# The MLP of the last four token blocks by Strassen's seven products, with weight sums formed on VectorE

## Chip, cores and metric

One Trainium2 chip; the kernel runs on 8 cores at once, each on its own 4096 tokens (half of one of the four sequences, plus 2048 tokens of context for the attention). The cores exchange nothing during the run. The metric is the device time of the slowest core in microseconds (us).

## What is computed

One hybrid decoder layer. Ahead of the part that matters here, a projection of the normalised input gives pooling features and q, k, v; a pooling mixer and a dilated attention mixer fill a 1024-wide `mixed`. Then, per token:

```python
h = h + jnp.einsum('bse,ed->bsd', mixed, w_out)                    # 1024 x 1024
c = rms_norm(h, mlp_norm_g)
ff = jnp.square(jax.nn.relu(jnp.einsum('bsd,df->bsf', c, w_up)))   # 1024 -> 4096
h = h + jnp.einsum('bsf,fd->bsd', ff, w_down)                      # 4096 -> 1024
```

Products are taken in bf16 with f32 accumulation; h stays in f32.

## The kernel before

The kernel is written by hand with explicit semaphores. A planner (`make_plan`) appends steps to one list; each engine then walks the list and issues its own part of every step, in that order, so the list is at the same time the order of TensorE (PE), VectorE (DVE), ScalarE (ACT), GpSimd (POOL) and of the queue on which SyncE (SP) issues the transfers.

Three stages follow one another: the projections, the attention of the core's eight heads in 400-odd steps, and the rest of the MLP. MLP work is spread between the attention's steps 212 and 386 (`spread(items[:cut], 212, 386)`, about three tiles to a step); what lies behind `cut` runs alone after the attention.

The MLP takes the 4096 tokens in eight blocks of 512. Its unit is the tile: one 128 x 1024 weight tile (256 KB, bf16) against a 1024 x 512 operand, which is eight matmuls of 128x512. A block has 8 "o" tiles (step CO: `w_out`, matmuls at L894, then a DVE addition to the residual h, L1200), one normalisation (CN: a matmul at L900, ACT at L1020 and L1022, then eight DVE multiplications, L1209), 32 "u" tiles (CU: `w_up`, L907; ACT takes the relu out of PSUM, L1027, into one of two buffers `rl`; DVE squares it, L1216) and 32 "d" tiles (CD: `w_down`, L916; each fourth is added to h by DVE, L1221, and stored, L1409). The o tiles of the next block stand between the first d tiles of this one.

The weight tiles come through a ring of NW = 12 buffers (`wring`). Step LW (L1404) loads tile w into buffer w % 12 as soon as tile w - 12 has been multiplied:

```python
w, (what, B, m, q) = k["wt"], k["tile"]
if w >= NW:
    ew.wait_ge(S["wc"], w - NW + 1)
```

While the attention runs, only two PSUM banks are left for the MLP (`P.banks = [b for b in P.banks if b < 2]`); a tile needs its bank's last reader done. On DVE the attention's own work is the multiplication of the exponentials by a bias table (L1176), whose result the attention's next matmuls read. LM (L1384) loads a block's `mixed` (1 MB) into `mixb`; XR (L1390) a block's residual (2 MB).

Two more places are touched. In the projection stage six table loads (step TH, L1328) each have a semaphore of their own (`hk_ld0` to `hk_ld5`), on which ACT's table exponentials (L982, L984) wait one by one. And the eight conversions of `w_down` to bf16 have one semaphore each (`conv_d0` to `conv_d7`).

Of the kernel before, what the change touches and what calls it, by code (L numbers as in the profile page):

```python
# [12 lines left out]
D = 1024  # L13
# [64 lines left out]

# [225 lines left out]
def table_load(P, pw):  # L304
    P.bump("hk_ld%d" % pw, 16)
    P.add("TH", pw=pw)
# [7 lines left out]
def convert(P):  # L314
    n = P.count("conv")
    i, part = n // 8, n % 8
    P.bump("conv_o" if i < 2 else "conv_u" if i < 10 else "conv_d%d" % (i - 10), 16)
    P.add("CONV", i=i, part=part, mm=P.total["mm"], sc=P.total.get("sc", 0))
# [124 lines left out]

def mlp_items():

    items = [("o", 0, m, 0) for m in range(8)] + [("n", 0, 0, 0)] + [("-", 0, 0, 0)] * 8
    for B in range(8):
        items += [("u", B, f, 0) for f in range(32)]
        for gi in range(32):
            items.append(("d", B, gi // 4, gi % 4))  # L450
            if B < 7:
# [8 lines left out]
TILES = [it for it in ITEMS if it[0] in "oud"]  # L460
TILE_AT = {it: w for w, it in enumerate(TILES)}


def load_weight(P):
    w = P.count("lw")
    if w < len(TILES):
        P.bump("wr%d" % (w % NW), 16)
        P.add("LW", wt=w, tile=TILES[w])


def load_mix(P, B):
    P.bump("mix_ld", 16)
    P.add("LM", B=B, stores={n: P.total[n] for n in ("ust0", "ust1", "ust2", "ust3", "yst0", "yst1")},
          free=TILE_AT[("o", B - 1, 7, 0)] + 1 if B else 0)

# [6 lines left out]
def mlp_item(P, it):  # L482
# [14 lines left out]
    if what == "o":  # L497
        bank, use = P.bank()
        P.bump("c_sq")
        P.add("CO", B=B, m=m, wt=w, bank=bank, use=use)  # L500
    elif what == "u":
        bank, use = P.bank()
        P.bump("ff")
        P.add("CU", B=B, f=m, wt=w, u=P.count("u"), bank=bank, use=use, ff_free=TILE_AT[("d", B - 1, 7, 3)] + 1 if B else 0)
        if B < 7 and m == 4:
            load_resid(P, B + 1)
        if B < 7 and m == 28:
# [12 lines left out]
    load_weight(P)  # L520


def make_plan():
# [48 lines left out]
    cut = ITEMS.index(("u", 3, 20, 0))  # L572
# [4 lines left out]
    for t in items[cut:]:  # L577
        t()
# [3 lines left out]
def build():  # L582
# [30 lines left out]
    mixs = nc.dram_tensor("mixs", [8, 128, NOWN], BF16).ap()  # L613

# [93 lines left out]
    assert C.at <= C_END, C.at  # L708

# [59 lines left out]
    def pe(e):  # L769
        ew = Once(e)  # L770
        ew.wait_ge(S["eps"], 5)
        for k in P.steps:
# [136 lines left out]
            elif kind == "CD":  # L909
# [4 lines left out]
                for j in range(8):  # L914
                    ew.wait_ge(S["ff"], 32 * k["B"] + 8 * q + j + 1)
                    t = e.matmul(bank(k["bank"]), lhsT=wring[k["wt"] % NW][:, j, :], rhs=ffT[:, 8 * q + j, :],  # L916
                                 start=q + j == 0, stop=q == 3 and j == 7)
                t.then_inc(S["wc"], 1)

    def act(e):  # L920
# [13 lines left out]
        for k in P.steps:  # L934
# [36 lines left out]
            elif kind == "TM":  # L971
                pw, hg = k["pw"], k["hg"]
                p, wh = pw // 2, pw % 2
                ew.wait_ge(S["hk_ld%d" % pw], 16)
# [48 lines left out]
            elif kind == "CU":  # L1023
# [3 lines left out]
                e.activation(out=rl[k["u"] % 2], in_=bank(k["bank"]), func=AF.Relu).then_inc(S["mb%d" % k["bank"]], 1)  # L1027

# [16 lines left out]
    def dve(e):  # L1045
# [9 lines left out]
        for k in P.steps:  # L1055
# [161 lines left out]
            elif kind == "CD":  # L1217
                if k["q"] == 3:
                    h = hT[k["B"] % 2][:, k["m"], :]
                    ew.wait_ge(S["wc"], k["wt"] + 1)  # L1220
                    e.tensor_tensor(out=h, in0=bank(k["bank"]), in1=h, op=ALU.add).then_inc(S["mb%d" % k["bank"]], 1)  # L1221

    def pool(e):
        ew = Once(e)
        e.dma_start(out=hvt, in_=c_hv).then_inc(S["hvc"], 16)
        for k in P.steps:
# [32 lines left out]
            elif kind == "WB":  # L1259
# [15 lines left out]
                e.tensor_tensor(out=d, in0=a, in1=c, op=ALU.add).then_inc(S["w_b"], 1)  # L1275
            elif kind == "CONV":
# [8 lines left out]
                else:  # L1285
                    e.dma_start(out=wdn_bf[i - 10, rows], in_=w_down[i - 10, rows]).then_inc(S["conv_d%d" % (i - 10)], 16)

    def sp(e):
# [7 lines left out]
        for k in P.steps:  # L1296
# [26 lines left out]
            elif kind == "TH":  # L1323
# [4 lines left out]
                e.dma_start(out=hk[pw].rearrange("p q h -> p (q h)"), in_=bass.AP(fd.tensor, (pw * 256 + 1) * 8, [[8, 128], [1, 1024]])).then_inc(S["hk_ld%d" % pw], 16)  # L1328
# [50 lines left out]
            elif kind == "LM":  # L1379
                for n, v in k["stores"].items():  # L1380
                    ew.wait_ge(S[n], v)
                if k["free"]:
                    ew.wait_ge(S["wc"], k["free"])
                e.dma_start(out=mixb, in_=mixs[:, :, k["B"] * 512:(k["B"] + 1) * 512].rearrange("k p t -> p k t")).then_inc(S["mix_ld"], 16)  # L1384
# [6 lines left out]
            elif kind == "LW":  # L1391
# [3 lines left out]
                if what == "o":  # L1395
# [68 lines left out]
```

## Time and profile before

| | us |
|---|---|
| timed, median of 3 runs (slowest core) | 1687.45 (1687.01 to 1688.84) |
| the profiled execution, its span (core 7, the slowest) | 1701.3 |
| the same execution, median span of cores 0 to 3, of cores 4 to 7 | 1678.4, 1692.7 |
| PE busy on core 7 | 1555.7 (91%) |
| DVE, ACT, POOL busy | 817.6 (48%), 696.8 (41%), 207.5 (12%) |
| share of PE in the chain that ended last | 81% (DMA 10%, DVE 3%, ACT 2%) |

The profiled execution is 13.9 us longer than the median of the timed runs, with the same program. The profile shows the slowest core; PE's clock was granted at 0.960 of full speed over its whole span. The stages on core 7: the projections until about 400 us, attention with MLP tiles between from 620 to 1123 us, and only MLP from there to the end.

### The profile page before, as it was taken

Reading aid. Unit: us, or ns where it says so; the run is one execution under the profiler, and the core shown is the slowest. Engines: PE = TensorE matmul, PEld = TensorE weight load, DVE = VectorE, ACT = ScalarE, POOL = GpSimd, SP = SyncE. Lnnn points to the kernel's source line nnn. Section 1 sums busy time; section 2 is a strip of 40 time slices with the busy share of each in tenths; the row PEclk is TensorE's granted clock in tenths of the full one; section 3 lists DMA queues with packets and bytes.
Section 4 is the critical chain, followed back from the end, with each engine's and each line's share of the span. In section 5 each row is a group of like instructions: output and inputs, shape, how many; then the busy total and the mean of one; then the engine's idle time right before and its main releaser. Section 6 shows DMA issues by size and latency. Waiting matters only on the chain.

```text
span 1701.3 us, 32107 instructions; the slowest of 8 cores (1668.9 to 1701.3 us)
## 1 busy us (share of the span) xinstructions
PE 1555.7 (91%) x10256; PEld 806.8 (47%) x10256; DVE 817.6 (48%) x1329; ACT 696.8 (41%) x1197; POOL 207.5 (12%) x272
## 2 busy tenths in 40 slices
PE   4999799798766789899899999999999999999999
PEld 1444344346665544455454555544444444444444
DVE  2376677577766556245433544452332333333320
ACT  2766776568866445234422543341131221221220
POOL 1336365453111000000000000000000000000000
PEclk8999899899888789899999999999999999999999
DMA  8799789966899646557645764666766756766553
GB/s 167 164 212 155 153 161 166 212 142 124 196 220 207 173 157 205 165 162 236 204 149 152 239 193 143 192 186 173 230 177 176 229 178 182 222 176 184 170 160 117
DMA packets 171584, 306.59 MB, mean 180 GB/s; under 512 B 38624, under 2 KB 76640, under 8 KB 166816
## 3 DMA queue, kind: packets, MB, share of 16 engines
q1 hardware_dynamic: 161104, 272.61, 55.1%
q0 software_dynamic: 9024, 31.62, 13.6%
q8 instruction: 91, 1.49, 0.3%
q10 hardware_dynamic: 1296, 0.31, 0.1%
q14 instruction: 69, 0.57, 0.1%
HBM read 290.93 MB, written 64.01 MB: 209 GB/s over the span
## 4 chain that ended last, share of the span: by engine, by line
PE 81%; DMA 10%; DVE 3%; issue 3%; ACT 2%; SPq 1%; POOL 0%; DVEq 0%; ACTq 0%; POOLq 0%
PE ps L916 26%; PE ps L907 25%; PE ps L806 12%; PE ps L894 7%; PE ps L844 5%; DMA ksc<-arena 3%; DMA arena<-vsc 2%; PE ps L873 2%; PE ps L882 2%; DMA arena<-xT 2%; PE ps L885 1%; DMA mixs<-arena 1%; DMA arena<-mixs 1%; PE ps L812 1%; DVE arena L1176 1%
## 5 line engine op out<-in xcount | busy, mean ns | idle before, releaser
L916 PE MATMUL ps<-arena 128*128 128x512 bf16 x2048 | 459.7, 381 | 0.0
L907 PE MATMUL ps<-arena 128*128 128x512 bf16 x2048 | 451.2, 380 | 0.0
L916 PEld LDWEIGHTS ps<-arena 128*128 128x128 bf16 x2048 | 199.9, 98 | 235.2 <-issue 4.3
L907 PEld LDWEIGHTS ps<-arena 128*128 128x128 bf16 x2048 | 199.1, 98 | 232.9 <-issue 3.2
L806 PE MATMUL ps<-arena 128*128 128x512 bf16 (+1 forms) x1280 | 292.3, 380 | 1.5 <-DVE arena L1063 1.5
L1216 DVE TENSOR_TENSOR arena<-arena 128x512 bf16<-128x512 f32 x256 | 176.8, 693 | 242.0 <-ACT arena L1027 242.0
L1027 ACT ACTIVATE arena<-ps 128x512 f32<-128x512 f32 x256 | 153.0, 598 | 340.5 <-PE ps L907 321.2
L993 ACT ACTIVATE arena<-ps 128x512 bf16<-128x512 f32 x384 | 203.0, 610 | 131.8 <-PE ps L844 90.6
L1176 DVE TENSOR_TENSOR arena<-arena 128x512 bf16<-128x512 bf16 x384 | 161.3, 429 | 121.2 <-ACT arena L993 84.7
L806 PEld LDWEIGHTS ps<-arena 128*128 128x128 bf16 x1280 | 124.6, 99 | 151.6 <-issue 11.3
L1015 ACT ACTIVATE arena<-arena 128x512 f32<-128x512 f32 x64 | 40.4, 631 | 258.8 <-DVE arena L1200 225.5
L844 PE MATMUL ps<-arena 128*128 128x128 bf16 x1536 | 134.2, 234 | 11.3 <-ACT arena L993 7.2
L894 PE MATMUL ps<-arena 128*128 128x512 bf16 x512 | 125.3, 391 | 20.6 <-DMA arena<-mixs 19.8
L1200 DVE TENSOR_TENSOR arena<-ps,arena 128x512 f32<-128x512 f32 x64 | 44.2, 691 | 176.4 <-PE ps L894 176.2
L1221 DVE TENSOR_TENSOR arena<-ps,arena 128x512 f32<-128x512 f32 x64 | 44.1, 689 | 149.9 <-PE ps L916 149.9
L844 PEld LDWEIGHTS ps<-arena 128*128 128x128 bf16 x1536 | 107.3, 123 | 15.6 <-issue 14.7
L894 PEld LDWEIGHTS ps<-arena 128*128 128x128 bf16 x512 | 50.4, 100 | 82.9 <-issue 28.1
L882 PE MATMUL ps<-arena 128*128 128x64 bf16 x1024 | 47.6, 201 | 36.2 <-DMA arena<-vsc 27.2
L1115 DVE TENSOR_TENSOR arena<-ps,arena 128x512 f32<-128x512 f32 x80 | 66.7, 837 | 26.9 <-PE ps L806 25.7
L958 ACT ACTIVATE arena<-arena 128x512 bf16<-128x512 f32 x80 | 49.7, 622 | 70.4 <-DVE arena L1115 70.3
L1257 POOL TENSOR_TENSOR arena<-arena 128x512 bf16<-128x512 f32 x48 | 65.7, 1370 | 86.3 <-ACT arena L966 74.7
L964 ACT ACTIVATE arena<-ps,small 128x512 f32<-128x512 f32 x80 | 54.6, 682 | 27.6 <-PE ps L812 27.5
(71 smaller groups left out, 1034.3 us busy)
## 6 DMA issues: line engine op xcount, KB each, us to landing
arena<-wup_bf SPq DMA_DIRECT2D x256, 256.0 KB, 3.3
arena<-wdn_bf SPq DMA_DIRECT2D x256, 256.0 KB, 3.0
arena<-xT SPq DMA_DIRECT2D x8, 2048.0 KB, 9.8
arena<-wo_bf SPq DMA_DIRECT2D x64, 256.0 KB, 3.2
out<-arena SPq DMA_DIRECT2D x64, 256.0 KB, 2.1
arena<-vsc SPq DMA_DIRECT2D x72, 192.0 KB, 6.2
arena<-vsc SPq DMA_DIRECT2D x16, 768.0 KB, 8.6
arena<-xT POOLq DMA_DIRECT2D x22, 512.0 KB, 11.8
```

Source lines behind the costliest of these rows:

```text
L806: t = e.matmul(o, lhsT=lhsT, rhs=rhs, start=kt == 0, stop=kt == 7)
L844: t = e.matmul(o, lhsT=lhsT, rhs=rhs, start=True, stop=True)
L882: t = e.matmul(o, lhsT=lhsT, rhs=x[:, :, par, :], start=first, stop=False, skip_group_check=True)
L894: t = e.matmul(bank(k["bank"]), lhsT=wring[k["wt"] % NW][:, j, :], rhs=mixb[:, j, :], start=j == 0, stop=j == 7)
L907: t = e.matmul(bank(k["bank"]), lhsT=wring[k["wt"] % NW][:, j, :], rhs=cT[:, j, :], start=j == 0, stop=j == 7)
L916: t = e.matmul(bank(k["bank"]), lhsT=wring[k["wt"] % NW][:, j, :], rhs=ffT[:, 8 * q + j, :], start=q + j == 0, stop=q == 3 and j == 7)
L993: e.activation(out=PTr[i % 4], in_=bank(b), func=AF.Exp).then_inc(S["mb%d" % b], 1)
L1027: e.activation(out=rl[k["u"] % 2], in_=bank(k["bank"]), func=AF.Relu).then_inc(S["mb%d" % k["bank"]], 1)
L1115: e.tensor_tensor(out=o, in0=x, in1=y, op=ALU.mult).then_inc(S["mb%d" % bk], 1)
L1176: e.tensor_tensor(out=PT[i % 4].rearrange("p (a b) -> p a b", a=2), in0=PTr[i % 4].rearrange("p (a b) -> p a b", a=2), in1=bass.AP(tab.ten ...
L1216: e.tensor_tensor(out=ffT[:, k["f"], :], in0=r, in1=r, op=ALU.mult).then_inc(S["ff"], 1)
L1257: e.tensor_tensor(out=zs[z % 5].rearrange("p (a r) -> p r a", r=4), in0=r4(raw[z % 4]), in1=r4(rsqk[z % 2]), op=ALU.mult).then_inc(S["z_mu ...
```

## The change

The first four blocks (`NSTD = 4`) stay as they were, in another order of tiles. Blocks 4 to 7 are taken in two pairs of 1024 tokens (`NPAIR = 2`), and each product of a pair is split 2 x 2 (weights in halves of both dimensions, the tokens of the two blocks side by side) and formed by Strassen's seven quarter products in place of eight. Up: 16 groups a pair, each a step MA (16 matmuls, four products) and a step MB (12 matmuls, three products), where a group of the same outputs took 32 matmuls before. Down: seven products of four steps MD of 16 matmuls each, 448 a pair in place of 512.

The products need sums of weights: five sums of 128x512 for each of 32 units. They are formed on VectorE (step WS, 5 x 32 operations, L1733 of the new file) from the ring tiles of blocks 0 to 2 at the time when these tiles are there anyway, into one buffer `wsum` of 640 KB (the first 2560 columns of `mixb`), and stored by SP to DRAM (`wus`, `wds`), from where the pairs load them as their weights. `up_order` and `down_order` move the tiles whose halves belong together next to one another. A ring tile that a sum still needs is not replaced until the sum is formed.

The normalised operands of a pair's blocks, the operand sums (CC, RC) and the combination of the products (MA, MB, MD) are VectorE's too; the out-projection of blocks 4 and 5 stands between the d tiles of block 3 (`TAIL`), that of blocks 6 and 7 inside the up groups of the first pair ("mx", `OUT_TILES`). Their h and normalised blocks go through DRAM (`hs`, `cs`). Two `mixed` loads (LX, 1 MB each) and two residual loads (HX, 2 MB each) for blocks 4 and 5 stand directly behind the attention. The `cut` moves up by eight places in the order of block 3's up tiles. The six `hk_ld` semaphores become one, as do the eight `conv_d`.

```diff
 def table_load(P, pw):
-    P.bump("hk_ld%d" % pw, 16)
+    P.bump("hk_ld", 16)
...
+NPAIR = 2
+NSTD = 8 - 2 * NPAIR
+UP_SUMS = ((0, 1, 2, 3, 4, 5), (6, 7, 8, 9, 10), (11, 12, 13, 14, 15), ())
+DOWN_SUMS = ((0,), (1,), (2, 3), ())
...
+def next_weights(P, w):
+
+    last = SUM_LAST.get(w, w)
+    if last > w:
+        P.held.setdefault(last, []).append(w)
+    else:
+        for x in P.held.pop(w, []) + [w]:
+            load_tile(P, x + NW)
...
+def weight_sums(P, w):
+
+    for n, (what, i, part, tiles) in enumerate(SUMS):
+        if tiles[-1] == w:
+            P.bump("ws_add", 5)
+            P.bump("ws_st", 16)
+            P.add("WS", n=n, what=what, i=i, part=part, tiles=tiles, mix_free=P.last_o)
...
-    cut = ITEMS.index(("u", 3, 20, 0))
+    cut = ITEMS.index(("u", 3, 12, 0))
...
     P.banks += [2, 3]
-    for t in items[cut:]:
-        t()
+    x_mix(P, X0)
+    x_resid(P, X0)
+    x_mix(P, X0 + 1)
+    x_resid(P, X0 + 1)
...
+    for it in SITEMS:
+        s_item(P, it)
...
+            elif kind == "WS":
...
+                if k["n"]:
+                    ew.wait_ge(S["ws_st"], 16 * k["n"])
...
+                for i, (x, y, op) in enumerate(((a11, a12, ALU.add), (a21, a22, ALU.add), (a11, a22, ALU.add),
+                                                (a21, a11, ALU.subtract), (a12, a22, ALU.subtract))):
+                    e.tensor_tensor(out=wsum[:, i, :], in0=x, in1=y, op=op).then_inc(S["ws_add"], 1)
...
+            elif kind == "WS":
+                ew.wait_ge(S["ws_add"], 5 * k["n"] + 5)
...
+                e.dma_start(out=dst, in_=wsum).then_inc(S["ws_st"], 16)
...
+            elif kind == "LX":
...
+                if p == 0:
+                    ew.wait_ge(S["wc"], TILE_AT[("o", NSTD - 1, 7, 0)] + 1)
+                    ew.wait_ge(S["ws_st"], k["sums"])
+                    for n in ("pv", "o_ln", "o_cp", "y_mul"):
+                        ew.wait_ge(S[n], P.total[n])
```

Over the whole program 256 matmuls of 128x512 fewer are issued: L894, L907 and L916 had 4608 of them; the lines that take their place have 4352.

**DVE, from the last d tiles of block 0 to the first squares of block 1.** L1176 is the attention's table multiplication, L1221 the addition of a finished d tile, L1216 the square of a u tile. Before:

```order
L1176 TENSOR_TENSOR arena<-arena 128x512 [waits mb2,pv]
L1176 TENSOR_TENSOR arena<-arena 128x512 [waits mb3,pv]
L1176 TENSOR_TENSOR arena<-arena 128x512 [waits mb2,pv]
L1176 TENSOR_TENSOR arena<-arena 128x512 [waits mb3,pv]
L1221 TENSOR_TENSOR arena<-ps,arena 128x512 [waits wc]
L1216 TENSOR_TENSOR arena<-arena 128x512 [waits mb0]
L1216 TENSOR_TENSOR arena<-arena 128x512 [waits mb1]
L1176 TENSOR_TENSOR arena<-arena 128x512 [waits mb2,pv]
L1176 TENSOR_TENSOR arena<-arena 128x512 [waits mb3,pv]
L1216 TENSOR_TENSOR arena<-arena 128x512 [waits mb0]
L1216 TENSOR_TENSOR arena<-arena 128x512 [waits mb1]
```

and with the change (L1673, L1718 and L1713 are the same three; L1733 is a weight sum, `wr` semaphores its ring tiles, `ws_st` the store of the sum before):

```order
L1673 TENSOR_TENSOR arena<-arena 128x512 [waits mb2,pv]
L1673 TENSOR_TENSOR arena<-arena 128x512 [waits mb3,pv]
L1733 TENSOR_TENSOR arena<-arena 128x512 [waits wr0,wr2,wr4,wr6,ws_st]
L1733 TENSOR_TENSOR arena<-arena 128x512 x4
L1733 TENSOR_TENSOR arena<-arena 128x512 [waits ws_st]
L1733 TENSOR_TENSOR arena<-arena 128x512 x4
L1718 TENSOR_TENSOR arena<-ps,arena 128x512 [waits wc]
L1733 TENSOR_TENSOR arena<-arena 128x512 [waits wr1,wr3,wr5,wr7,ws_st]
L1733 TENSOR_TENSOR arena<-arena 128x512 x4
L1733 TENSOR_TENSOR arena<-arena 128x512 [waits ws_st]
L1733 TENSOR_TENSOR arena<-arena 128x512 x4
L1673 TENSOR_TENSOR arena<-arena 128x512 [waits mb2,pv]
```

Between two multiplications of the attention stand now four sums of five operations each, and each of the four waits for a store.

**SP, at the end of the attention.** L1372 stores an attention output of 128 KB into `mixs`, L1404 loads a ring tile, L1384 a block's `mixed`. Before:

```order
L1372 DMA mixs<-arena 128x512 [waits y_mul]
L1404 DMA arena<-wup_bf 128x1024 [waits wc] x8
L1372 DMA mixs<-arena 128x512 [waits y_mul] x2
L1404 DMA arena<-wdn_bf 128x1024 [waits wc]
L1404 DMA arena<-wo_bf 128x1024 [waits wc]
L1404 DMA arena<-wdn_bf 128x1024 [waits wc] x2
L1404 DMA arena<-wo_bf 128x1024 [waits wc]
L1404 DMA arena<-wdn_bf 128x1024 [waits wc] x2
L1404 DMA arena<-wo_bf 128x1024 [waits wc]
L1384 DMA arena<-mixs 128x8x512 [waits yst0,yst1]
```

and with the change (L1989, L2025 the stores and ring tiles; L2073 is LX, L2082 HX):

```order
L2025 DMA arena<-wup_bf 128x1024 [waits wc] x4
L2025 DMA arena<-wdn_bf 128x1024 [waits wc]
L2025 DMA arena<-wo_bf 128x1024 [waits wc]
L2025 DMA arena<-wdn_bf 128x1024 [waits wc]
L2025 DMA arena<-wo_bf 128x1024 [waits wc]
L1989 DMA mixs<-arena 128x512 [waits y_mul] x2
L2073 DMA arena<-mixs 128x8x512 [waits yst0,yst1,ws_st,pv,o_ln,o_cp]
L2082 DMA arena<-xT 128x4096
L2073 DMA arena<-mixs 128x8x512
L2082 DMA arena<-xT 128x4096
L2025 DMA arena<-wdn_bf 128x1024 [waits wc]
L2025 DMA arena<-wo_bf 128x1024 [waits wc]
```

Four large loads stand now behind the last two stores and ahead of the next ring tiles, and the first of them waits for those stores (`yst0`, `yst1`).

**ACT, in the projection stage, at the first table exponentials.** L944, L958, L964 and L966 belong to the normalisations of the projection; L982 is a table exponential. Before:

```order
L966 ACTIVATE arena<-arena 128x512 [waits mb7]
L944 ACTIVATE arena<-arena 128x1024
L958 ACTIVATE arena<-arena 128x512 [waits mb4]
L982 ACTIVATE arena<-arena 128x4x4x8 [waits hk_ld0]
L982 ACTIVATE arena<-arena 128x4x4x8 x3
L944 ACTIVATE arena<-arena 128x1024
L970 ACTIVATE arena<-ps,small 128x512 [waits u_mm]
```

and with the change:

```order
L1414 ACTIVATE arena<-arena 128x512 [waits mb7]
L1392 ACTIVATE arena<-arena 128x1024
L1406 ACTIVATE arena<-arena 128x512 [waits mb4]
L1430 ACTIVATE arena<-arena 128x4x4x8 [waits hk_ld]
L1430 ACTIVATE arena<-arena 128x4x4x8 x3
L1392 ACTIVATE arena<-arena 128x1024
L1418 ACTIVATE arena<-ps,small 128x512 [waits u_mm]
```

The order is the same; the wait at the first exponential is now for all six table loads (`hk_ld`), and the later waits for `hk_ld1` to `hk_ld5` are gone.

## Rows read from the trace of the kernel before

**Rows 1.** Spans and clocks of the cores (us, mean granted TensorE clock), core 7.

```profile
core 7: 1701.3 us, clock 0.960
```

**Rows 2.** Busy time of each engine, 1140 to 1640 us; columns as in its head.

```profile
core 7: us, PE busy (x) PEld busy (x) DVE busy (x) ACT busy (x) POOL busy (x), PEclk, DMA share, GB/s
1140.00:1640.00 500.00, 500.00 (x2318) 226.69 (x2317) 171.58 (x254) 102.51 (x169) 0.00 (x0) 1.00 0.64 190
```

**Rows 3.** PE's timeline in a step of the attention (start us, us).

```profile
702.25 1.89 PE L894 MATMUL ps<-arena 128*128 128x512 bf16 x8
703.97 3.62 PE L916 MATMUL ps<-arena 128*128 128x512 bf16 x16
708.41 1.89 PE L894 MATMUL ps<-arena 128*128 128x512 bf16 x8
```

**Rows 4.** The chain that ended last, one piece of it (start us, us).

```profile
750.56 5.18 PE ps L916 x24
```

**Rows 5.** Groups of instructions (busy us, mean ns | idle before, releaser).

```profile
L1216 DVE TENSOR_TENSOR arena<-arena 128x512 bf16<-128x512 f32 x256 | 176.8, 693 | 242.0 <-ACT arena L1027 242.0
L1027 ACT ACTIVATE arena<-ps 128x512 f32<-128x512 f32 x256 | 153.0, 598 | 340.5 <-PE ps L907 321.2
...
L1176 DVE TENSOR_TENSOR arena<-arena 128x512 bf16<-128x512 bf16 x384 | 161.3, 429 | 121.2 <-ACT arena L993 84.7
...
L1221 DVE TENSOR_TENSOR arena<-ps,arena 128x512 f32<-128x512 f32 x64 | 44.1, 689 | 149.9 <-PE ps L916 149.9
```

**Rows 6.** DVE's timeline at a normalisation during the attention.

```profile
749.61 5.39 DVE L1209 SCALAR_TENSOR_TENSOR arena<-arena,small 128x512 bf16<-128x512 f32 x8 [2.19 <-ACT arena L1022]
...
756.12 0.74 DVE L1176 TENSOR_TENSOR arena<-arena 128x512 bf16<-128x512 bf16 x2
```

**Rows 7.** DMA issues, 620 to 1130 us (KB each, median us to landing).

```profile
arena<-wup_bf SPq DMA_DIRECT2D x112, 256.0 KB, 3.7
...
arena<-xT SPq DMA_DIRECT2D x4, 2048.0 KB, 9.8
...
out<-arena SPq DMA_DIRECT2D x24, 256.0 KB, 2.1
...
arena<-mixs SPq DMA_DIRECT2D x3, 1024.0 KB, 6.0
```

**Rows 8.** Stores of 128 KB at L1315, 40 to 60 us.

```profile
DMA to landing us min/median/max: 1.7/1.7/2.2
```

**Rows 9.** A ring load (L1404) issued 1 us after a residual load.

```profile
L1404 SPq DMA_DIRECT2D arena<-wup_bf x1: 320/320/320, 1222.1 to 1222.1; - x1
...
DMA to landing us min/median/max: 8.5/8.5/8.5
```

**Rows 10.** PE's timeline, then SP's, at the end of the attention.

```profile
1123.19 13.11 PE L907 MATMUL ps<-arena 128*128 128x512 bf16 x60
...
1127.33 1.45 SPq L1372 DMA_DIRECT2D mixs<-arena  x2
```

**Rows 11.** The sixth table load (L1328): its issue, its landing.

```profile
L1328 SPq DMA_DIRECT2D arena<-fd x1: 4300/4300/4300, 151.4 to 151.4; - x1
...
DMA to landing us min/median/max: 29.3/29.3/29.3
```

**Rows 12.** The table exponentials (L982): ns of one, first and last start.

```profile
L982 ACT ACTIVATE arena<-arena x32: 402/416/428, 158.8 to 201.6; 128x128 bf16<-128x128 f32 x32
```

**Rows 13.** ACT's timeline, then PE's, around that place.

```profile
166.03 0.63 ACT L966 ACTIVATE arena<-arena 128x512 f32<-128x512 f32 x1
179.22 0.63 ACT L958 ACTIVATE arena<-arena 128x512 bf16<-128x512 f32 x1 [12.56 <-DVE arena L1115]
...
163.75 0.38 PE L812 MATMUL ps<-arena,bones 128*128 128x512 bf16 x1 [0.47 <-ACT arena L958]
...
180.10 0.59 PE L812 MATMUL ps<-arena,bones 128*128 128x512 bf16 x1 [10.80 <-ACT arena L958]
```

**Rows 14.** Busy time of the engines in a stretch behind a PE stall.

```profile
842.20:848.00 5.80, 5.77 (x34) 3.20 (x35) 0.69 (x1) 1.25 (x3) 0.00 (x0) 0.50 0.59 206
```

More of the change, by code:

```diff
@@ L459, with sum_list @@
+TAIL[22] = [("cc", 0, 0, 0), ("cc", 0, 1, 0)]
+TAIL[23] = [("cc", 0, 2, 0), ("cc", 0, 3, 0), ("hx", X0 + 3, 0, 0)]
+TAIL[24] = [("cc", 0, 4, 0)]
 ITEMS = mlp_items()
-TILES = [it for it in ITEMS if it[0] in "oud"]
+TILES = [it for it in ITEMS if it[0] in "oudx"]
 TILE_AT = {it: w for w, it in enumerate(TILES)}
-def load_weight(P):
-    w = P.count("lw")
+UP_AT = {(B, f): i for B in range(NSTD) for i, f in enumerate(up_order(B))}
+def sum_list():
+    sums = []
+    for what, B, m, q in TILES:
+        w = TILE_AT[what, B, m, q]
+        if what == "u" and m >= 16 and m - 16 in UP_SUMS[B]:
+            sums.append(("u", m - 16, 0, (w - 1, w)))
+        if what == "d" and m >= 4 and m - 4 in DOWN_SUMS[B] and q >= 2:
+            sums += [("d", m - 4, 2 * (q - 2) + h, (w - 6, w - 4, w - 2, w)) for h in range(2)]
+    return sums
@@ new lines, with strassen_items @@
+READS_BEFORE = [sum(len(DOWN_READS[q]) for q in DOWN_PRODUCTS[:i]) * 4 for i in range(8)]
+LAST_READ = {3: "12", 4: "21", 1: "22", 7: "11"}
+C_PRODUCTS = (1, 3, 4, 6, 7)
+OPERANDS = {1: ("11", "22", 1), 3: ("12", "22", -1), 4: ("21", "11", -1), 6: ("11", "12", 1), 7: ("21", "22", 1)}
+def strassen_items():
+    out = []
+    for p in range(NPAIR):
+        more = p + 1 < NPAIR
+        tiles = [(X0 + 2 * p + 2 + t, m) for t in range(2) for m in range(8)] if more else []
+        for g in range(16):
+            out.append(("MA", p, g, 0))
+            n = OUT_TILES[g] if more else 0
+            if n:
+                out.append(("mx",) + tiles.pop(0) + (0,))
+            out.append(("MB", p, g, 0))
+            if n == 2:
+                out.append(("mx",) + tiles.pop(0) + (0,))
+            if more:
+                for t, at in ((0, 5), (1, 11)):
+                    X = X0 + 2 * p + 2 + t
+                    if g == at:
+                        out.append(("xn", X, 0, 0))
+                    if at < g <= at + 4:
+                        out += [("xc", X, 2 * (g - at - 1), 0), ("xc", X, 2 * (g - at - 1) + 1, 0)]
+        assert not tiles
+        for k in range(7):
+            for j in range(4):
+                out.append(("MD", p, k, j))
+    return out
@@ L500, in mlp_item @@
         P.add("CO", B=B, m=m, wt=w, bank=bank, use=use)
+        P.last_o = w + 1
     elif what == "u":
@@ new lines, in hx_load, with x_mix @@
+def hx_load(P, p, t):
+    X = X0 + 2 * p + t
+    P.bump("xr_ld%d" % t, 16)
+    P.hx_val["h", X] = P.total["xr_ld%d" % t]
+    last = min(X + 2, 7 - (7 - X) % 2)
+    P.add("HL", X=X, t=t, p=p, stored=P.total.get("hs_st%d" % t, 0), c=8 * last + 8,
+          outs={"st%d" % (8 * t + m): P.total["st%d" % (8 * t + m)] for m in range(8)} if p else {})
+def x_mix(P, X):
+    if X < X0 or X >= 8:
+        return
+    t, p = (X - X0) % 2, (X - X0) // 2
+    P.mx_val[X] = P.bump(("mix_ld", "mx_ld1")[t], 16) + 16
+    P.add("LX", X=X, t=t, p=p, stores={n: P.total[n] for n in ("ust0", "ust1", "ust2", "ust3", "yst0", "yst1")},
+          sums=P.total.get("ws_st", 0))
```

592 lines of the change are left out of this document (575 added, 17 removed).

## The prediction

> **What bounds the kernel now.** I read the clocks of the cores first: core 7 is the slowest, 1701.3 us at a granted clock of 0.960 [rows 1], so that the 13.9 us over the timed median are the profiled execution's own. The sum below is made against 1701.3 and carried to the timed runs by taking 13.9 off at the end. Then the busy time by stretches: from 1140 to 1640 us PE is busy 500.00 of 500.00 us at a full clock, while DVE works 171.58 and ACT 102.51 [rows 2]. Behind the attention the kernel is nothing but matmuls back to back, so each matmul taken out there is worth its whole issue time. The timeline of the attention shows a step of it: the o tile starts at 702.25, the next one at 708.41, and three tiles (one L894, two L916) lie between [rows 3], 6.16 us or 2.05 a tile with the attention's own matmuls. PE sets the pace there too. The chain gives the price of one matmul: 24 in 5.18 us, 0.216 each [rows 4].
>
> **What the change removes.** 256 matmuls of 128x512, all in the pairs: 256 x 0.216 = **-55.3 us**. This holds if VectorE and ACT keep up. An up group of 28 matmuls lasts 6.04 us. It asks seven DVE operations at about 0.69 (additions from PSUM cost 0.689, squares 0.693 [rows 5]), 4.9 us, and seven of ACT at 0.598, 4.2 us. A product of the down part lasts 64 x 0.216 = 13.8 us and asks up to eight additions and four operand sums, at most 8 x 0.69 + 4 x 1.3 = 10.7. Both lie beside PE's work. What does not: the first group waits for the last addition of block 3, the pairs change twice, and in groups 12 to 15 of the first pair two normalisation products a group (0.67 each, 5.39 for eight [rows 6]) lift DVE to 6.2 and, where each waits for the one before, to about 6.8 against 6.04. **+5** (2 to 12).
>
> **The weight sums.** Five DVE operations follow each other, 0.33 apart (two in 0.74 where one takes 0.43 [rows 5, 6]): 4 x 0.33 + 0.43 = 1.75 us. The 128x512 sums read other buffers than they write and no wait stands between them, so I take the spacing and not five durations. The Trainium skill, "VectorE: DVE Perf Modes", section "The DRAIN you can't avoid", says that after each VectorE operation the next does not start until the pipe is empty, and adds that one that isn't held starts earlier; by the first half the five would take 2.15 us and the dense places some 28 x 0.4 = 11 us more. The two operations in 0.74 us speak against that here.
>
> The dear part is that there is one buffer. Each sum waits until the store of the one before has landed, and DVE does everything in program order: squares, additions and the attention's multiplications queue behind that wait. No store of 640 KB is in the trace. 128 KB land in 1.7 us [rows 8], 256 KB in 2.1 [rows 7], 0.4 for each further 128 KB, so 640 KB in 3.3; with 0.2 for hand-over I take W = 3.5. It is nearest to these two, being a store from SBUF on the same queue. Ends: 2.1 (W = 2.3), should size not matter, and the 6.0 of a 1 MB load [rows 7], W = 6.2.
>
> One sum costs 1.75 + W = 5.25 us at least from start to start, while two tiles, after which an up sum falls due, take 4.1. PE can run ahead of DVE by two banks and two relu buffers, about 3.5 us. By places:
> - Block 0's six up sums: 5 x (5.25 - 4.1) - 3.5 = 2.3, and one store stands behind a 2 MB residual load, +4: **6**.
> - Four down sums of block 0 and five up sums of block 1 in one run: 9 x 1.75 + 8 x 3.5 + 1.45 (two squares before PE moves on) = 45.2 us, against 16 tiles x 2.04 = 32.6: 12.6, and +3 for stores behind loads: **15.5**. The same run follows in block 1 to 2: **15.5**.
> - Eight down sums at the end of block 2, begun some 7 us late because block 3's normalisation stands ahead: 7 + 8 x 1.75 + 7 x 3.5 + 1.45 = 47, against 14 tiles, 28.6: **18.4**.
>
> Together **+55**. With W = 2.3 it is about 0 + 6 + 6 + 10 = 22; with 6.2, 20 + 37 + 37 + 37 = 131. Nothing hides these once the slack of 3.5 us is used up: DVE's operations wait for PE and ACT before [rows 5], and now PE would wait for DVE.
>
> **The loads at the attention's end.** Behind the last table product SP stores two outputs at 1127.33, 4.1 us after the last attention matmul group gives way to pure u tiles at 1123.19 [rows 10]. LX then waits for these stores (3.4 us or so beside loads; 1.7 alone [rows 8]), and LX, HX, LX, HX bring 6 MB ahead of the next ring tile. The queue is first in, first out as far as rows show: a ring load issued 1 us after a 2 MB load landed in 8.5 us [rows 9] where 3.7 is usual [rows 7]. 2 MB take about 7 us of stream (9.8 less the start-up of a small one), 6 MB 20 to 22. So the next tile lands 29 to 30 us after 1123.19, while the ring's 12 tiles last 12 x 1.73 = 20.7. **+9** (5 to 14).
>
> **The merged table semaphore.** ACT begins its exponentials at 158.8 [rows 12] when the first of six loads is there; the sixth is issued at 151.4 and lands 29.3 later, at 180.7 [rows 11]. With one semaphore ACT stands from 158.8 to 180.7. It idles anyway between 166.7 and 179.2 [rows 13], so only its work of 158.8 to 166.7 slips, and PE loses what it does from 163.75 on (about 5.5 us) and restarts some 5 us later than the 180.10 of [rows 13]. At most 11; the projection has idle places that win some back: **+7** (0 to 11).
>
> **The clock.** Behind a stall of PE the trace grants 0.50 (1.2 GHz) for 5.8 us [rows 14], which costs about 2 to 3 us each time. Three or so such stalls are new: **+6** (2 to 10).
>
> Other edits go at nothing: merged `conv_d` (conversions end long before the first d tile), the x tiles, and the added h and operand traffic (DMA share 0.64 [rows 2]; hidden behind 6 ring slots of 512 KB; without this cover 2 MB would cost some 7 us each).
>
> **Sum:** -55.3 + 5 + 55.4 + 9 + 7 + 6 = +27. 1701.3 + 27 = 1728.4; less 13.9, **1715 us** timed.
>
> **Rivals.**
> 1. *The stores land fast (faster).* If 640 KB land in 2.1 us like 256 KB, W = 2.3, the sums cost 22 and the clock 4: -55.3 + 5 + 22 + 9 + 7 + 4 = -8, 1680 us; with the three other terms at their low ends (2, 5, 0) and 2 for the clock, -24, 1664. It decides where the sums cost 28, a landing of 2.4 us; with the other terms low, near 3.0. For it: the queue is lightly loaded while ring tiles are held, and the store has long rows. Against it: loads of 256 KB land in 3.7 us in that stretch [rows 7]. Chance 0.27.
> 2. *The stores land behind the loads.* SP's queue holds ring loads all the time; a landing of 5 us gives 15 + 29 + 29 + 30 = 103 for the sums, +48 on the forecast, 1762. Against it: outputs of 256 KB land in 2.1 us on the same queue [rows 7]. Chance 0.12.
> 3. *VectorE bounds the up groups.* If the seven dependent operations of a group, each waiting for the one before, take about 0.8 with the waits and the operand reads, plus ACT's hand-overs, 6.9 instead of 4.9, each of 32 groups is 0.86 longer: +28, 1743. For it: three chained additions stand on one accumulator in a step. Against it: two groups' buffers alternate. Chance 0.08.
> 4. *No change within what can be told* (0.2%, about 3.4 us, is what a measurement of this kernel separates): 0.05.
>
> That the change does not do what it says is excluded by its count of matmuls, 256 fewer. The forecast itself keeps 0.48.
>
> **Numbers.** Faster 0.27; same 0.05; slower 0.48 + 0.12 + 0.08 = 0.68. The forecast's own range is 1698 to 1740, from W of 3.0 to 4.2 and half the bounds of the other terms. To hold 8 in 10 the range takes in most of rival 1 (to 1662) and all but the upper half of rival 2: 1662 to 1762.
>
> **What would show it.** Right: the weight sums in groups of five with idle time ahead of the first, released by the store; their landing near 3.3 us; PE idle, released by DVE, between block 0's first u tiles and block 3's, some 55 us more than before; a gap of about 9 us some 21 us after the attention; ACT idle at the first exponential until all tables are there; the pairs with PE full and 55 us shorter. Wrong: PE busy through the sums (the stores then land within 2.4 us, or PE has more slack than 3.5 us), or up groups longer than 6.1 us.

## The result and the profile after

The changed kernel took 1775.76 us (median of 4 runs, 1758.07 to 1781.28), the kernel before 1688.14 in the same comparison: ratio 1.0493, 95% interval 1.044 to 1.0547; 88 us lie between the medians. The forecast had the sign, not the size: 1715, and a range that ended at 1762. In some executions the cores of one die run at a lower clock and take several per cent longer; the times and ratios of kernels here leave those executions out.

The profiled execution spans 1777.3 us on core 0, the slowest. Its first lines:

```profile
span 1777.3 us, 32169 instructions; the slowest of 8 cores (1728.3 to 1777.3 us)
## 1 busy us (share of the span) xinstructions
PE 1526.8 (86%) x10000; PEld 782.6 (44%) x10000; DVE 1003.5 (56%) x1663; ACT 737.8 (42%) x1293; POOL 245.1 (14%) x300
```

PE has 256 instructions fewer and is busy 29 us less, yet the span is longer: its share fell from 91% to 86%.

To find where, I took the same four events from each trace, as the start of a VectorE instruction on each of the 8 cores, and the median of the cores: the first addition of an o tile (L1200 before, L1697 now), the first square of block 0 and of block 3 (L1216, L1713), the last addition of a finished d tile of block 3 (L1221, L1718), and the end. This table, of times between these events in us, one execution each, carries most of what follows:

| | to the first o tile | block 0's first u tile to block 3's | to the end of block 3 | from there to the end |
|---|---|---|---|---|
| before | 567.9 | 470.8 | 127.6 | 488.0 |
| the change | 580.1 | 563.4 | 152.7 | 426.0 |
| sums left out (e1) | 595.4 | 469.2 | 158.5 | 433.4 |
| additions only (e2) | 582.4 | 476.6 | 154.7 | 435.3 |
| six table semaphores (e3) | 560.7 | 569.2 | 154.2 | 428.2 |
| loads split (e4) | 593.6 | 561.3 | 146.9 | 427.8 |
| residual load late (e5) | 587.5 | 556.8 | 155.5 | 432.1 |
| ring of eight (e6) | 585.7 | 529.9 | 152.8 | 427.9 |
| sums spread (e7) | 585.7 | 548.1 | 173.0 | 431.8 |
| all four (e8) | 564.6 | 533.5 | 156.0 | 431.9 |
| residual load early (e9) | 573.4 | 519.3 | 155.4 | 431.2 |
| GpSimd's queue (e10) | 570.9 | 517.0 | 155.6 | 430.5 |
| o tiles late (e12) | 561.7 | 491.8 | 156.9 | 430.5 |

(Between the first o tile and block 0's first u tile lie 31 to 33 us in all of them.) The change gained 62 us in the last column, of which 13.8 are the eight o tiles (8 x 8 x 0.216) that it does ahead of block 3's end instead of behind it. It lost 92.6 where the weight sums are formed.

In that stretch, core 0 after the change, and core 7 before it (busy time of each engine, as [rows 2]):

```profile
623.20:1190.20 567.00, 473.08 (x3335) 246.36 (x3333) 265.81 (x531) 173.68 (x311) 0.00 (x0) 0.93 0.63 189
```

```profile
613.50:1085.90 472.40, 452.13 (x3316) 241.29 (x3315) 218.13 (x376) 175.06 (x312) 0.00 (x0) 0.97 0.61 186
```

PE stands idle 93.9 us (567.00 - 473.08) against 20.3 before, 74 us more. The nearly equal number of matmuls also keeps it busy 21 us longer, at a mean granted clock of 0.93 against 0.97. Who PE waits for in that stretch (us in total, times, longest):

```profile
PE ps L1256 <- ACT arena L1475: 46.6, 11, 9.2
PE ps L1243 <- DMA arena<-mixs: 17.9, 3, 11.2
PE ps L1265 <- DMA arena<-wdn_bf: 15.2, 2, 8.9
PE ps L1256 <- DVE arena L1718: 7.3, 3, 3.2
```

The largest line names ACT, which is only the messenger. The relu of a u tile (L1475) needs one of two buffers that VectorE's square empties, and VectorE stands at a weight sum (VectorE's timeline, then one line of ACT's; idle before and releaser in brackets):

```profile
631.85 1.77 DVE L1733 TENSOR_TENSOR arena<-arena 128x512 bf16<-128x512 bf16 x5 [1.67 <-DMA wus<-arena]
633.53 0.75 DVE L1673 TENSOR_TENSOR arena<-arena 128x512 bf16<-128x512 bf16 x2
634.20 1.29 DVE L1713 TENSOR_TENSOR arena<-arena 128x512 bf16<-128x512 f32 x2
637.29 1.77 DVE L1733 TENSOR_TENSOR arena<-arena 128x512 bf16<-128x512 bf16 x5 [1.81 <-DMA wus<-arena]
...
651.33 1.77 DVE L1733 TENSOR_TENSOR arena<-arena 128x512 bf16<-128x512 bf16 x5 [10.39 <-DMA wus<-arena]
...
653.79 1.20 ACT L1475 ACTIVATE arena<-ps 128x512 f32<-128x512 f32 x2 [10.88 <-DVE arena L1713]
```

From sum to sum it is 5.44 us (631.85 to 637.29), close to the 5.25 forecast; five additions take 1.77. (By the first half of the rule of the Trainium skill, "VectorE: DVE Perf Modes", section "The DRAIN you can't avoid", they would take 2.15; the measurement stands by the second half, that an operation that isn't held starts earlier.) The sum after that comes 14 us later, because a 2 MB residual load was issued 2.5 us ahead of the store. PE shows what that costs:

```profile
641.75 3.62 PE L1256 MATMUL ps<-arena 128*128 128x512 bf16 x16
654.53 3.57 PE L1256 MATMUL ps<-arena 128*128 128x512 bf16 x8 [9.16 <-ACT arena L1475]
```

9.16 us idle, and then eight matmuls in 3.57 us where sixteen took 3.62: the half clock [rows 14]. The landings of all 32 stores (min, median, max), and VectorE's idle time for them, from the line of the store and that of the sum:

```profile
DMA to landing us min/median/max: 3.1/4.0/12.1
```

```profile
  DMA wds<-arena: 57.5, 14
  DMA wus<-arena: 49.5, 13
```

27 waits, 107 us. The experiments separate this from the smaller losses.

PE's second wait, for a block's `mixed`, is not new. In the kernel before it is most of the 20.3 idle us of that stretch:

```profile
PE ps L894 <- DMA arena<-mixs: 13.4, 2, 9.0
```

LM also waits for the landing of the attention's last output stores (`yst0`, `yst1`), and that is what it waits for here: after the change the store issued at 695.11 landed at 703.60, LM followed at 703.77, and PE stood 11.2 us. A store of 128 KB that took 1.7 us alone [rows 8] took 8.5 behind nine loads issued in the 9 us ahead of it.

### The profile page after: what moved, and what is told of

Read it like the earlier page. It is cut to its first block, busy times and chain, and to the rows that moved or that the text cites. A ratio compares the mean times of both kernels' runs of the same rounds, so it can differ in the third digit from the quotient of the medians.

```text
span 1777.3 us, 32169 instructions; the slowest of 8 cores (1728.3 to 1777.3 us)
## 1 busy us (share of the span) xinstructions
PE 1526.8 (86%) x10000; PEld 782.6 (44%) x10000; DVE 1003.5 (56%) x1663; ACT 737.8 (42%) x1293; POOL 245.1 (14%) x300
## 4 chain that ended last, share of the span: by engine, by line
PE 64%; DMA 20%; DVE 6%; issue 4%; ACT 3%; SPq 2%; DVEq 0%; POOL 0%; ACTq 0%; POOLq 0%
PE ps L1155 11%; PE ps L1364 11%; PE ps L1331 9%; PE ps L1265 9%; PE ps L1256 7%; PE ps L1193 4%; PE ps L1243 3%; DMA wds<-arena 3%; PE ps L1288 3%; DMA wus<-arena 3%; DMA arena<-mixs 2%; DVE arena L1733 2%; DMA mixs<-arena 2%; DMA arena<-vsc 2%; DMA arena<-xT 1%
## 5 line engine op out<-in xcount | busy, mean ns | idle before, releaser
L1256 PE MATMUL ps<-arena 128*128 128x512 bf16 x1024 | 245.7, 397 | 59.4 <-ACT arena L1475 52.1
L1265 PE MATMUL ps<-arena 128*128 128x512 bf16 x1024 | 238.9, 386 | 19.5 <-DMA arena<-wdn_bf 19.5
L1673 DVE TENSOR_TENSOR arena<-arena 128x512 bf16<-128x512 bf16 x384 | 159.0, 429 | 119.9 <-ACT arena L1441 87.6
L1331 PE MATMUL ps<-arena 128*128 128x512 bf16 x896 | 197.3, 379 | 3.7 <-DVE arena L1823 1.0
L1364 PE MATMUL ps<-arena 128*128 128x512 bf16 x896 | 193.7, 379 | 0.0
L1155 PEld LDWEIGHTS ps<-arena 128*128 128x128 bf16 x1280 | 124.7, 99 | 151.7 <-issue 12.6
L1256 PEld LDWEIGHTS ps<-arena 128*128 128x128 bf16 x1024 | 101.0, 101 | 184.6 <-issue 85.8
L1475 ACT ACTIVATE arena<-ps 128x512 f32<-128x512 f32 x128 | 76.5, 598 | 205.7 <-DVE arena L1713 124.2
L1265 PEld LDWEIGHTS ps<-arena 128*128 128x128 bf16 x1024 | 100.0, 99 | 137.6 <-issue 29.0
L1193 PE MATMUL ps<-arena 128*128 128x128 bf16 x1536 | 133.3, 233 | 13.9 <-ACT arena L1441 7.7
L1331 PEld LDWEIGHTS ps<-arena 128*128 128x128 bf16 x896 | 87.2, 98 | 111.1 <-issue 8.3
L1364 PEld LDWEIGHTS ps<-arena 128*128 128x128 bf16 x896 | 87.7, 98 | 105.7
L1713 DVE TENSOR_TENSOR arena<-arena 128x512 bf16<-128x512 f32 x128 | 86.8, 693 | 60.5 <-ACT arena L1475 60.4
L1733 DVE TENSOR_TENSOR arena<-arena 128x512 bf16<-128x512 bf16 x160 | 56.5, 420 | 106.9 <-DMA wds<-arena 57.5
L1193 PEld LDWEIGHTS ps<-arena 128*128 128x128 bf16 x1536 | 106.2, 123 | 18.9 <-issue 17.8
L1885 POOL TENSOR_TENSOR arena<-arena 128x512 f32<-128x512 f32 x4 | 5.1, 1270 | 765.6 <-ACT arena L1483 765.6
L1243 PE MATMUL ps<-arena 128*128 128x512 bf16 x256 | 65.4, 405 | 23.8 <-DMA arena<-mixs 23.8
L1823 DVE TENSOR_TENSOR arena<-ps,arena 128x512 f32<-128x512 f32 x72 | 48.1, 687 | 64.4 <-PE ps L1364 64.4
L1612 DVE TENSOR_TENSOR arena<-ps,arena 128x512 f32<-128x512 f32 x80 | 66.8, 838 | 24.9 <-PE ps L1155 23.7
```

Source lines behind the costliest of these rows:

```text
L1155: t = e.matmul(o, lhsT=lhsT, rhs=rhs, start=kt == 0, stop=kt == 7)
L1193: t = e.matmul(o, lhsT=lhsT, rhs=rhs, start=True, stop=True)
L1331: t = e.matmul(bank(bk), lhsT=mring[r][:, 512 * i + 128 * j:512 * i + 128 * j + 128], rhs=cop[y][:, j, :], start=kind == "MA" and j == 0, ...
L1364: t = e.matmul(bank(bk), lhsT=mring[r][:, 128 * i:128 * i + 128], rhs=rhs, start=kk != 6 and i == 0, stop=i == 15, skip_group_check=True)
L1673: e.tensor_tensor(out=PT[i % 4].rearrange("p (a b) -> p a b", a=2), in0=PTr[i % 4].rearrange("p (a b) -> p a b", a=2), in1=bass.AP(tab.ten ...
L1713: e.tensor_tensor(out=ffT[:, k["f"], :], in0=r, in1=r, op=ALU.mult).then_inc(S["ff"], 1)
```

## The experiments

All ratios are to the kernel before on the same chip. The median of that was 1698.9 us beside e1 to e4, 1703.7 beside e5 to e8, 1702.9 beside e9 to e11 and 1688.4 beside e12, so an expectation in us is held against the result by its ratio to the 1688.14 from which it was worked out.

**e1, no sums, and e2, no stores.** What the sums cost in all, and what of it is waiting. In e1:

```diff
-SUMS = sum_list()
+SUMS = []
```

In e2 the sums stay, their stores and the waits for them go, and a sum waits for the additions of the one before alone:

```diff
-                if k["n"]:
-                    ew.wait_ge(S["ws_st"], 16 * k["n"])
+                ew.wait_ge(S["ws_add"], 5 * k["n"])
...
-                e.dma_start(out=dst, in_=wsum).then_inc(S["ws_st"], 16)
```

> Leaves out the weight sums: no VectorE additions for them, no stores, no held ring tiles; the pairs read plain weights of the same sizes in their place, so the output is not the reference's. Theory A (DVE standing at the wait for the one sum buffer costs PE some 92 us between the first up tile of block 0 and that of block 3, as the milestones of the two traces show): 1776 - 92 = 1684 us, and the same milestones of blocks 0 to 2 as far apart as before the change. Rival B (the 92 us come from the new order of tiles or from the clock, not from the sums): above 1740.

> Keeps the 160 additions and the held ring tiles, but leaves out the stores and so the waits for them; the pairs read plain weights in place of the sums, so the output is not the reference's. Theory A (the wait for the store is the cost, the additions are not): 1684 to 1695 us. Rival C (VectorE's time for 160 additions, or the held ring tiles, slow the first blocks by themselves): 1720 to 1776, in proportion to what they cost.

e1: ratio 0.9973 (0.9934 to 1.0011). e2: 1.0035 (0.9999 to 1.0071). The stretch of blocks 0 to 2 falls from 563.4 us to 469.2 and 476.6: the additions and the held ring tiles cost 7 us, the stores and the waits for them 87. Both ratios are theory A's (1684 and 1684 to 1695 are 0.998 and 0.998 to 1.004); rivals B and C fall. (e2 takes away the stores' own traffic together with the waits; e12 below, which keeps all stores, parts the two.) Without sums the change still gains next to nothing: its other parts lose nearly all that the pairs win.

**e3, six table semaphores.**

```diff
-                ew.wait_ge(S["hk_ld"], 96)
+                ew.wait_ge(S["hk_ld%d" % pw], 16)
```

> The change with the six table semaphores of before. Theory A (ACT stands at the first table exponential until the sixth load has landed, and the attention and MLP start 12 us later for it): 1764 us, the first o tile's addition 12 us earlier. Rival D (that delay is given back later, or comes from elsewhere): 1773 to 1779.

1761.74 us, ratio 1.0365 (1.029 to 1.0439), a larger gain than the 1764 us (1.045) of theory A; rival D falls. The first o tile comes 19.4 us earlier than in the change. All traces with one semaphore (the change, e1, e2, e4 to e7) have it between 580 and 595 us, those with three or six between 561 and 573. The wait itself, on ACT of the change's core 0, at the first table exponential (L1430):

```profile
174.22 1.38 ACT L1430 ACTIVATE arena<-arena 128x128 bf16<-128x128 f32 x4 [17.30 <-DMA arena<-fd]
```

**e4, the loads at the attention's end.**

```diff
-    x_mix(P, X0 + 1)
-    x_resid(P, X0 + 1)
...
+TAIL[1] = TAIL[1] + [("lx", X0 + 1, 0, 0)]
+TAIL[2] = TAIL[2] + [("hx", X0 + 1, 0, 0)]
```

> The change with the mixed and residual loads of block 5 moved from directly behind the attention to the second and third d tile of block 3; those of block 4 stay. Theory A (the ring runs dry because 6 MB stand ahead of its next tile; with 3 MB it lasts): 8 to 12 us less, 1764 to 1768, and the 24 us of stalls in block 3's down part gone but for a few. Rival E (the transfers only move and block 5's x tiles wait instead): 1773 to 1779.

1780.08 us, ratio 1.0481 (1.0418 to 1.0543): the total does not tell the theories apart. The stage shows a gain: 146.9 us against 152.7. PE's three waits there in the change add up to 8.9 us (4.3 for a ring tile, 3.9 for VectorE's o addition, whose residual load landed 14.2 us after its issue, 0.7 for the mixed block); in e4 no ring tile is waited for. The 6 us drown in the first column, where these two traces differ by 13.5. The 24 us of stalls in the expectation were too many: they counted the 13.8 us of moved o tiles as waiting.

**e5, the residual load behind the up sums.**

```diff
-        if B < NSTD - 1 and at == 4:
+        if B < NSTD - 1 and at == 14:
```

> The change with the 2 MB residual load of the next block issued after the 15th up tile of a block and no longer after the 5th, so that it stands behind the up sums' stores. Theory A (three stores landed in 12.1, 9.6 and 9.9 us because this load was ahead of them, 3.5 to 4 otherwise, and PE pays for each): 8.6 + 5.8 + 6.0 = 20 us less, 1756 us. Rival G (PE's run-ahead covers part, or the load delays the ring tiles instead): 1766 to 1776.

1792.87 us, ratio 1.0495 (1.043 to 1.056): nothing gained in all, 6.6 us in the stretch. The long waits of VectorE did go (34.9 us for up sums in place of 49.5, none above 3.5), but PE's waits for the mixed block grew. Core 4 of e5, PE's waits from 590 to 1210 us:

```profile
PE ps L1256 <- ACT arena L1475: 40.7, 18, 8.0
PE ps L1243 <- DMA arena<-mixs: 39.9, 4, 15.6
```

Three of the four waits for `mixed`, 31.8 us, lie in the stretch, where the change had 17.9. The 2 MB do not stand in front of that load: the residual load issued at 679.09 landed at 693.78. SP's timeline around the longest wait (L1989 stores an attention output, L2003 is LM):

```profile
712.29 0.38 SPq L1989 DMA_DIRECT2D mixs<-arena  x1
721.51 0.37 SPq L2003 DMA_DIRECT2D arena<-mixs  x1
```

The store landed at 721.35, 9.1 us after its issue, and LM left 0.16 us later, so PE waits for a store that lands late among the attention's and the ring's loads. The total is rival G's; that the load delays the ring tiles instead is not shown (PE waits for `wdn_bf` 15.0 us, against 15.2 in the change).

**e6, a ring of eight slots.** Eight slots fit where five stood; each addition has its slot and its store:

```diff
+                    t = 5 * k["n"] + i
+                    if t >= 8:
+                        ew.wait_ge(S["ws_s%d" % (t // 2 % 4)], 32 * (t // 8))
-                    e.tensor_tensor(out=wsum[:, i, :], in0=x, in1=y, op=op).then_inc(S["ws_add"], 1)
+                    e.tensor_tensor(out=wsum[:, t % 8, :], in0=x, in1=y, op=op).then_inc(S["ws_add"], 1)
```

> The change with the sums written into a ring of eight 128 KB slots (all of the buffer of 1 MB that five slots had), each stored as soon as it is formed; an addition waits for the store of eight additions before, not of one. Theory A (the single buffer is the wait): the up sums' waits go but where a 2 MB load stands ahead, four down sums in a row still fill eight slots; of 87 us of waiting some 35 remain: 1720 to 1730 us. Rival F (the stores' transfer time and the queue's five issues for each sum are the cost, not the buffer): above 1750.

1747.95 us, ratio 1.0269 (1.0229 to 1.0309); the stretch 529.9 us, 33.5 less. VectorE's waits went from 107 to 66 us. Theory A had 1.019 to 1.025, rival F above 1.037: nearly the gain of theory A. Up sums behind a 2 MB load still wait (38.5 us on that line).

**e7, the sums further apart**, with the one buffer, and the residual load later still (`at == 25`), two edits in one:

```diff
+    for g in UP_SUMS[B]:
+        gs += [rest.pop(0), g]
...
-        if tiles[-1] == w:
+        if at == w:
```

> The change with one buffer as it is, but the sums further apart: a pair of up tiles without a sum before each pair with one (a sum every four tiles, 8.2 us), the four down sums of a unit one to a tile, and the residual load after the 26th up tile. Theory A (a cycle of 5.5 to 6.5 us hides where 8.2 lie between two sums and costs where only 2 do): the 16 up sums cost next to nothing, the four groups of down sums about 10 to 12 us each, 87 goes down to 45: 1730 to 1740. Rival H (VectorE stands at the wait wherever the sum is, as nothing else can pass it): above 1755.

1784.32 us, ratio 1.0493 (1.045 to 1.0537): no gain, where theory A had 1.025 to 1.031, though VectorE's waits fell to 58 us in all: the stretch fell by 15.3 us, and the next column of the table grew by 20.3. Core 2 of e7, PE's waits from 590 to 1210 us:

```profile
PE ps L1246 <- DMA arena<-mixs: 49.6, 4, 21.2
PE ps L1259 <- DMA arena<-wup_bf: 38.0, 5, 12.1
```

The time is rival H's, the reason is not: the wait of the sums went to the ring and to the mixed block. Tiles held longer are reloaded later, and the residual load, late here too, stands among them. How much each of the two edits took is not shown.

**e8, all four together** (ring of eight, spread, three table semaphores, split loads).

> Ring of eight slots, sums spread, residual load after the 26th up tile, the table loads on three semaphores instead of one, and block 5's loads apart from block 4's. Theory A: the waits fall from 87 to 5 to 15 us, the tables give 12 to 15 back, the loads 6: 1776 - 77 - 13 - 6 = 1680 us, 0.5% below the kernel before (ratio 0.985 to 1.0). Rival F (transfer and issue time of the stores): above 1700, ratio above 1.005.

1736.38 us, ratio 1.0191 (1.0139 to 1.0243), where 1680 was expected; rival F's figure. VectorE waits only 29 us now, but PE waits 42.5 us for mixed blocks and 32 for ring tiles. So most of what is left in this stretch stands behind SyncE's queue: ring tiles, and the output stores for which LM waits (9.4, 10.3 and 7.7 us to landing before the three waits).

**e9, the residual load early, and e10, GpSimd's queue.** e9 also moves the first up sum of a block back, to the tenth up tile (the sixth in block 0).

```diff
-        if B < NSTD - 1 and at == 25:
+        if B < NSTD - 1 and at == (3 if B else 0):
```

e10 moves the step WS from SyncE's program to GpSimd's, unchanged.

> As the run with all four edits, but the residual load is issued at the fourth up tile of a block (the first in block 0), and the first up sum stands at the tenth (the sixth in block 0), then one every four tiles; so neither does a store stand behind the 2 MB, nor does that load hold up the load of the mixed block. Theory A (in the run with all four edits PE lost 14, 9 and 14 us between the last up tile and the first finished down tile of blocks 0 to 2, waiting for the mixed block behind the late residual load): some 30 us less than there, ratio 0.998 to 1.006. Rival F (the additional stores and issues slow the ring tiles wherever the residual load stands): ratio above 1.012.

> The same with the sums' stores issued by GpSimd on its own queue in place of SyncE's. Theory A (what is left of the loss is ring tiles that queue behind stores which wait for VectorE): 5 to 15 us less than with SyncE's queue, ratio 0.99 to 1.0. Rival I (the software queue lands later, or takes time from VectorE): slower than with SyncE's queue by 5 us or more.

e9: 1728.34 us, ratio 1.0126 (1.0077 to 1.0174), 14 us off the stretch where 30 were expected. Theory A's mark is missed; rival F's, above 1.012, is just met, with an interval that reaches below it. PE still waits 32.8 us for mixed blocks (42.5 in e8), though the 2 MB now land 43 us or more before the output stores in front of them are issued. Those stores took 9.0, 8.9 and 6.7 us, so the late residual load was the smaller part of the wait. e10: ratio 1.0114 (1.0049 to 1.018), 2 us less in the stretch and not to be told from e9; neither theory's mark was met.

**e11, GpSimd's queue alone**, on the change as it is.

> The change itself, single buffer and order as they are, with only the sums' stores on GpSimd's queue. Theory A (one buffer: a sum waits for a landing of 3.3 to 4 us whatever the queue, but not behind a 2 MB load): 15 to 25 us less than the change, ratio 1.035 to 1.04. Rival J (the queue was most of the wait): ratio below 1.02. Rival I (the software queue lands later): 1.05 or more.

Only one of its six runs can be compared: 1813.94 us, 1.065 of the kernel before beside it (the change: 1.0493). On cores 0 to 3 of its trace (granted clock 0.93) the stretch from block 0's first u tile to block 3's is 599 us, against 563 in the change. The stores landed later (min, median, max on core 0 of e11):

```profile
DMA to landing us min/median/max: 3.8/5.4/9.2
```

5.4 against 4.0, and VectorE waited 140 us for them, against 107. That speaks for rival I and against theory A and rival J, on one run and one trace. The Trainium skill, "DMA: Bandwidth & Descriptors", section "SWDGE vs HWDGE vs iDMA", says that the two kinds of queue feed different internal queues of the same engines, which take turns between them: so another queue would be a place beside a long load but no faster path. The longest landing, behind a 2 MB load in both, fell from 12.1 to 9.2 us, which agrees; no run here separates the turns from the queue's own start-up.

**e12, o tiles late**, on top of e10: the next block's o tiles have until the fifth down tile, so the stores and loads in front of them have time.

```diff
+O_AT = (4, 5, 7, 8, 10, 11, 13, 14)
-                if gi < 16 and gi % 2 == 0:
-                    items.append(("o", B + 1, gi // 2, 0))
+                if gi in O_AT:
+                    items.append(("o", B + 1, O_AT.index(gi), 0))
...
-        if B < NSTD - 1 and at == (3 if B else 0):
+        if B < NSTD - 1 and at == (12 if B else 0):
```

> As the run on GpSimd's queue with all edits, but with the next block's eight o tiles moved from the first 15 to the 5th to 15th down tiles, and the residual load of blocks 1 and 2 at the 13th up tile in place of the fourth. Theory A (what is left, some 40 us between the first up tile of block 0 and that of block 3, is PE waiting for the mixed block, 6.7 to 11.4 us a block, and for ring tiles behind the residual load, 7 us a block): 25 us less than there, 0.985 to 1.0 of the kernel before. Rival F (20 MB of stores in some 500 us take transfer time that the ring tiles need, wherever the loads stand): the waits come back at other tiles, ratio 1.006 to 1.012.

1687.82 us against 1688.4, ratio 1.0013 (0.9986 to 1.004): no difference from the kernel before can be told any more. The stretch fell by 25.2 us, as theory A had it; the total just misses its mark. The stretch is 71.6 us shorter than in the change with all stores kept, so most of the 87 us of e2 was waiting and order, not the stores' traffic. Core 3 of e12, PE's waits from 590 to 1210 us:

```profile
PE ps L1265 <- DMA arena<-wup_bf: 19.3, 3, 7.1
PE ps L1252 <- DMA arena<-mixs: 12.1, 3, 6.5
PE ps L1274 <- DMA arena<-wdn_bf: 7.7, 2, 4.7
```

No version with the sums beat the kernel before. Against it e12 still loses 21 us where the sums are formed, and 15.5 (29.3 less the moved o tiles' 13.8) up to the end of block 3.

## Why the prediction was right or wrong

By core medians the profiled change lost 68.4 us (the table's rows, with 0.5 ahead of block 0); the sum had +27. Step by step:

- **The pairs, -55.3 and +5.** Right. -62.0 less the o tiles' 13.8 is -48.2 where the sum had -50.3. In pair 1's up groups PE waits for VectorE once, 1.0 us at the first, so rival 3 falls (core 0, busy time from 1600 to 1700 us, up groups until 1676):

```profile
1600.00:1700.00 100.00, 100.00 (x465) 45.34 (x464) 78.99 (x112) 49.02 (x92) 0.00 (x0) 1.00 0.59 196
```

- **The weight sums, +55, and the clock, +6.** This is the step that failed, by its size: together 61 forecast, 92.6 measured. The mechanism, VectorE at the wait for the one buffer's store, is shown by e2 with e12. Place by place, from the same core medians, cut at the last square of each block: block 0's six up sums 12.7 (forecast 6), the two runs of four down and five up sums 29.9 and 19.8 (15.5 each), the eight down sums 30.2 (18.4). Three things were too small. *W*: the sum's 3.5 us held a landing of 3.3; it was 4.0 in the median, 3.1 to 5.1 for up sums with no large load ahead, 3.3 to 5.2 for down sums. *The 2 MB load*: "+4" and "+3" for a store behind it were 8.6 (12.1 against 3.5), 5.6 and 6: in each of the three blocks one store landed only after the load, though [rows 9] had shown a ring load do just that. *The clock*: "three or so stalls" were 11 behind ACT and VectorE alone, and PE's busy time grew by 21 us where +6 was forecast.
- **The loads at the attention's end, +9.** Near in size (+25.1 less 13.8 is 11.3), in part by another path: the one gap of about 9 us at the ring was 4.3 us at the ring, 3.9 behind a residual load and 0.7 for the mixed block, and on core 0 a wait of 5.5 us behind the last weight sum falls into this column too.
- **The table semaphore, +7.** Too small: 12.2 in the first trace, some 20 by e3. The sum took its cover from core 7 [rows 13], whose ACT idled 12.6 us in that execution. PE's busy time from 150 to 190 us was 28 us on cores 6 and 7 before, but 32 to 37 on the other six; with the change it is 19 to 26 on all. The slowest core of one execution was not a fair sample.
- **The 13.9 us taken off at the end.** Sound: they bring the slow profiled execution back to the timed median, 1687.45, and the forecast is +27 on that. The same surplus is why the slowest cores of the two profiled executions lie 76.0 us apart (1777.3 less 1701.3) and the timed medians 88: the kernel before was profiled 13.9 us over its median, the change 1.5 over its own (1777.3 against 1775.76).
- **The rivals.** 1 falls: no store landed under 3.1 us. 2, a landing of 5 us with 103 for the sums and 1762 in all, came nearest to the time and had 0.12; its mechanism, a store behind the loads, shows clearly only in the three stores behind the residual load: a down sum's store with ring loads in flight ahead of it (986.05) landed in 4.0 us, one with none (793.59) in 5.0. What none of them held: once the sums wait less, PE waits for ring tiles and mixed blocks behind SyncE's queue (e5, e7, e8).

What stays open: why down sums' stores land in 3.3 us at one place (1141.28) and 5.0 at another (793.59) with no load of this core within 3 us ahead of either.

## What to carry to other kernels

A single buffer whose next use waits for a store to land costs its landing each time, and an in-order engine hands that wait to everything queued behind it; price it by the worst load that can stand ahead of the store, and count the half-clock time behind the long stalls. Removing the wait only pays if what shares its queue has room: with two banks and 12 ring tiles, repairs of the sums alone moved much of the stall from VectorE to the ring and to the mixed block, until a later place for the o tiles (e12) brought the stretch to 21 us of where it had been. When a load is late, look at its issue first: this one waited for a small store's landing. And take the cover for a moved wait from several cores: the slowest one may idle at that very place.

## What was unexpected of the hardware

A 640 KB store from SBUF landed in 3.1 to 3.5 us at best, as two smaller stores had suggested [rows 7, 8], but in 12.1 behind a 2 MB load issued 2.5 us ahead of it. On GpSimd's queue the same store took 5.4 us in the median, while its 128 KB pieces took 5.2 there in e12 (2.0 to 10.8). Stalls of PE of 3.9 and 4.3 us were followed by matmuls at or near the half clock: eight in 3.28 us at 1257.76 (granted 0.56 from 1257.7 to 1261) and eight in 3.57 at 1265.38, behind the one wait for a ring tile at the attention's end.
